# Layer ends of a two-block network: sums of deviations beside the gate, tiles handed on one by one, modulation rows read in the last end

**Trace summary.** The page is one execution under the profiler, slowest core; times in us unless marked ns, Lnnn a source line. Parts: engine busy times, 40 slices in busy tenths (PEclk is TensorE's granted clock), DMA queues, the critical chain, the costliest instruction groups (busy, mean ns, idle before and its releaser), DMA issues.

```text
span 3422.0 us, 41844 instructions
## 1 busy us (share of the span) xinstructions
PE 3025.3 (88%) x17994; PEld 2499.8 (73%) x17994; DVE 1625.9 (48%) x2528; ACT 985.9 (29%) x1506; POOL 84.6 (2%) x131
## 2 busy tenths in 40 slices
PE   7987787899977969999987789999999999876899
PEld 7973476777767958887744468887888878773898
DVE  4675253167765653332435343333433243675464
ACT  3312231122233332222324432222222223223443
POOL 0012100000000000000000000000000000000000
PEclk9998898989998989999988899999999999887999
DMA  5549842323424432223210022223222233100353
GB/s 202 178 134 327 251 143 93 124 99 124 146 85 143 146 106 89 96 84 101 104 62 1 1 74 99 95 81 109 86 98 76 97 115 123 37 29 1 101 176 131
DMA packets 63640, 373.59 MB, mean 109 GB/s; under 512 B 11336, under 2 KB 12840, under 8 KB 28576
## 3 DMA queue, kind: packets, MB, share of 16 engines
q1 hardware_dynamic: 53744, 350.77, 30.1%
q0 software_dynamic: 7376, 19.62, 2.0%
q10 hardware_dynamic: 2336, 0.52, 0.1%
HBM read 365.16 MB, written 3.29 MB: 108 GB/s over the span
## 4 chain that ended last, share of the span: by engine, by line
PE 82%; DVE 10%; DMA 4%; ACT 3%; issue 1%; POOL 0%; DVEq 0%; ACTq 0%; POOLq 0%
PE bank L275 18%; PE bank L277 18%; PE bank L276 18%; PE bank L1224 3%; DMA ring<-in_ada_s 3%; PE bank L800 2%; PE bank L2118 2%; PE bank L2613 2%; PE bank L2606 1%; PE bank L582 1%; PE bank L2141 1%; PE bank L1312 1%; DVE st L2173 1%; DVE w_lo L262 1%; PE bank L291 1%; PE bank L1300 1%
## 5 line engine op out<-in xcount | busy, mean ns | idle before, releaser
L262 DVE TENSOR_TENSOR w_lo<-ring,w_hi 128x1024 fp32r<-128x1024 f32 (+3 forms) x527 | 571.6, 1092 | 704.2 <-ACT w_hi L254 702.9
L275 PE MATMUL bank<-x_hi,w_hi 128*128 128x256 f32 (+1 forms) x2480 | 840.6, 339 | 58.8 <-DVE x_lo L341 36.9
L276 PE MATMUL bank<-x_lo,w_hi 128*128 128x256 f32 (+1 forms) x2480 | 836.1, 337 | 0.0
L277 PE MATMUL bank<-x_hi,w_lo 128*128 128x256 f32 (+1 forms) x2480 | 836.0, 337 | 0.0
L254 ACT CAST w_hi<-ring 128x1024 fp32r<-128x1024 f32 (+3 forms) x527 | 490.6, 941 | 899.7 <-PE bank L277 799.7
L275 PEld LDWEIGHTS bank<-x_hi,w_hi 128*128 128x128 f32 x2480 | 473.1, 191 | 114.5 <-issue 24.3
L277 PEld LDWEIGHTS bank<-x_hi,w_lo 128*128 128x128 f32 x2480 | 473.1, 191 | 49.5
L276 PEld LDWEIGHTS bank<-x_lo,w_hi 128*128 128x128 f32 x2480 | 473.2, 191 | 49.1
L275 PE MATMUL bank<-u_hi,w_hi 128*128 128x512 f32 (+1 forms) x704 | 258.8, 368 | 3.1 <-DVE w_lo L262 3.0
L277 PE MATMUL bank<-u_hi,w_lo 128*128 128x512 f32 (+1 forms) x704 | 255.3, 363 | 0.0
L276 PE MATMUL bank<-u_lo,w_hi 128*128 128x512 f32 (+1 forms) x704 | 255.2, 363 | 0.0
(11 more groups left out here) (528 smaller groups left out, 3891.8 us busy)
## 6 DMA issues: line engine op xcount, KB each, us to landing
ring<-in_ada_s SPq DMA_DIRECT2D x40, 1024.0 KB, 10.9
ring<-in_conv_in SPq DMA_DIRECT2D x32, 1024.0 KB, 4.9
ring<-in_ada_r SPq DMA_DIRECT2D x32, 1024.0 KB, 5.1
ring<-in_f00a SPq DMA_DIRECT2D x22, 1024.0 KB, 4.9
ring<-in_f01a SPq DMA_DIRECT2D x22, 1024.0 KB, 5.0
ring<-in_f10a SPq DMA_DIRECT2D x22, 1024.0 KB, 5.0
ring<-in_f11a SPq DMA_DIRECT2D x22, 1024.0 KB, 5.0
ring<-in_ple SPq DMA_DIRECT2D x32, 640.0 KB, 3.9
```

Source lines behind the costliest of these rows:

```text
L262: dve.tensor_tensor(fr(lo[:, 0:w]), self.ring[:, c % NS, at:at + w], hi[:, 0:w], SUB).then_inc(*self.lo_done.up())
L275: pe.matmul(out, wh, xh, start=start and k == 0, stop=False)
L276: pe.matmul(out, wh, xl, start=False, stop=False)
L277: mm = pe.matmul(out, wl, xh, start=False, stop=stop and end)
```

**Timings so far.**

| what | value |
| --- | --- |
| median of 3 runs | 3419.7 us (3415.87 to 3420.67) |
| the profiled execution's own time | 3423.29 us |
| its span in the trace | 3422.0 us |
| granted clock of TensorE, mean | 0.933 |
| TensorE (PE) busy | 3025.3 us, 88% |
| VectorE (DVE) busy | 1625.9 us, 48% |
| ScalarE (ACT) busy | 985.9 us, 29% |
| chain that ended last | PE 82%, DVE 10%, DMA 4%, ACT 3% |
| of it, DMA of `ada_s` chunks | 3% |

**Task.**

```python
ALPHA = (2 * DEPTH) ** 0.25
# first block, layer l; y is the mixer's output before its projection
r = ALPHA * h + y @ w_out
r = r + sigmoid(r @ ple_gate[l]) * (p[l] @ ple_proj[l])
h = layer_norm(r, ln_g[l], ln_b[l])

def layer_norm(h, g, b, eps=1e-5):
    mu = h.mean(-1, keepdims=True)
    var = square(h - mu).mean(-1, keepdims=True)
    return (h - mu) * rsqrt(var + eps) * g + b

# second block, layer l
mod_x = split(silu(c) @ ada_w[l] + ada_b[l], 9)        # the same for the context
x = x + 0.5 * gate * swiglu(modulate(rms_norm(x, g), shift, scale), w1, w3, w2)
```

**Patch.** Four things change. In `tail` the sums run beside the gate: the first tile's mean over its 128 features is subtracted from all tiles, each tile's sum and sum of squares are added in quarters (each quarter of the tokens on its own 32 rows) while later tiles are gated, and the variance is the mean square less the squared mean. The normalised tiles are finished one by one (VectorE multiplies, ScalarE adds the bias) and raise `xt`, for which the next layer waits by tile; its first weights are rounded before that. Rounding of `y` and `x` goes by tiles or halves, with the first two products interleaved by tile. Of the `ada` rows four instead of five are made in the state-space layer; eight chunks move to the last round of the RWKV layer, two between its steps instead of one. The rows are read and turned in the fourth layer's `tail`, and the context is loaded there. In the second block the root's reciprocal is brought back by 32-row matmuls into four banks, and the last tile's square is taken in two halves.

```diff
-ADA_SSM = 5
+ADA_SSM = 4
 def multiply_pair(self, outs, p, nk, x, ready):
-        pe.wait_ge(*self.lo_done.at(p + 2))
         for k in range(nk):
             pe.wait_ge(*ready(k))
...
+                if k == 0:
+                    pe.wait_ge(*self.lo_done.at(p + c + 1))
 def conv_layer(m, l):  # tensor
-        pe.wait_ge(*s.x_ready.at(2))
+        m.multiply_pair(bank[0:2], p0, KT, x_at, lambda k: x.x_ready.at(k + 1))
...
+def rest_tile(m, up, rounded, hi, lo, x, k):
+    m.nc.vector.wait_ge(*rounded.at(k + 1))
+    m.nc.vector.tensor_tensor(fr(lo[:, k, :]), x[:, k, :], hi[:, k, :], SUB).then_inc(*up.up())
 def tail(...):  # tensor
-        pe.wait_ge(*s.y_ready.at(2))
-        for i in range(KT):
+        m.multiply_pair(bank[0:2], p0, KT, y_at, y_in)
+        for i in range(2, KT):
             m.multiply(bank[i], p0 + i, KT, y_at)
         pe.wait_ge(*s.r_ready.at(KT))
+        if ada:
+            ada.tensor()
         for i in range(KT):
-            if i >= 4:
-                pe.wait_ge(*s.gated.at(i - 3))
-            m.multiply(bank[i % 4], g0 + 2 * i, KT, r_at)
-            m.multiply(bank[4 + i % 4], g0 + 2 * i + 1, 2, p_at)
-        pe.wait_ge(*s.gated.at(KT))
-        for k in range(KT):
-            mm = pe.matmul(bank[0], m.ones, R2[:, k, :], start=k == 0, stop=k == KT - 1)
-        mm.then_inc(*n.mean.up())
-        pe.wait_ge(*n.sq.at(1))
-        for k in range(KT):
-            mm = pe.matmul(bank[1], m.ones, sq[:, k, :], start=k == 0, stop=k == KT - 1)
-        mm.then_inc(*n.var.up())
+            if i >= 3:
+                pe.wait_ge(*s.gated.at(i - 2))
+            m.multiply(bank[i % 3], g0 + 2 * i, KT, r_at)
+            m.multiply(bank[4 + i % 3], g0 + 2 * i + 1, 2, p_at)
+            if i == 1:
...
+                pe.wait_ge(*s.gated.at(1))
+                pe.matmul(first_bank, m.ones, dev[:, 0, :], start=True, stop=True).then_inc(*n.first.up())
+                pe.wait_ge(*n.first_out.at(1))
+            for k in (range(2) if i == 2 else range(i - 1, i) if i > 2 else ()):
+                both_sums(k)
+        both_sums(KT - 1)
+        pe.wait_ge(*n.mean.at(1))
+        bring_quarters(m, pick, m.low4[:, :, 0:w], em).then_inc(*n.mean_back.up())
+        pe.wait_ge(*n.rstd.at(1))
+        bring_quarters(m, pick, m.high4[:, :, 0:w], rs).then_inc(*n.rstd_back.up())
+        if follow:
+            follow.tensor()
+    def both_sums(k):
+        pe.wait_ge(*dev_at(k))
+        mm = sum_quarters(m, sums, dev[:, k, :], k == 0, k == KT - 1)
...
+        pe.wait_ge(*n.sq.at(k + 1))
+        mm = sum_quarters(m, squares, R[:, k, :], k == 0, k == KT - 1)
 def tail(...):  # scalar
-        act.wait_ge(*n.dev.at(1))
-        act.activation(sq, dev, ACT.Square).then_inc(*n.sq.up())
+        square(KT - 1)
         act.wait_ge(*n.rstd_in.at(1))
         act.activation(rs, rs, ACT.Sqrt).then_inc(*n.root.up())
+        for k in range(KT - 1):
+            act.wait_ge(*n.z.at(k + 1))
+            act.activation(X[:, k, :], dev[:, k, :], ACT.Identity, bias=m.col("ln_b", 8 * l + k)).then_inc(*m.xt.up())
+            if follow and k:
+                follow.scalar(k - 1)
 def tail(...):  # vector
+            if i >= 2:
+                dve.tensor_tensor(R[:, i, :], R[:, i, :], first, ADD).then_inc(*V.did())
...
-        dve.scalar_tensor_tensor(dev, bc(bank[0], KT), -1.0 / D, R2, MUL, ADD).then_inc(*n.dev.up())
-        dve.wait_ge(*n.var.at(1))
-        dve.tensor_scalar(rs, bank[1], 1.0 / D, LN_EPS, MUL, ADD).then_inc(*n.rstd_in.up())
+        dve.scalar_tensor_tensor(rs, squares[:, 0:w], 1.0 / D, e2, MUL, SUB).then_inc(*n.rstd_in.up())
+        dve.wait_ge(*n.mean_back.at(1))
+        centre(0)
         dve.wait_ge(*n.root.at(1))
-        dve.reciprocal(rs, rs).then_inc(*V.did())
-        dve.wait_ge(*V.done())
-        dve.tensor_tensor(dev, dev, bc(rs, KT), MUL).then_inc(*V.did())
-        dve.wait_ge(*V.done())
+        dve.reciprocal(rs, rs).then_inc(*n.rstd.up())
+        centre(4)
+        dve.wait_ge(*n.rstd_back.at(1))
         for k in range(KT):
-            op = dve.tensor_scalar(X[:, k, :], dev[:, k, :], m.col("ln_g", 8 * l + k),
-                                   m.col("ln_b", 8 * l + k), MUL, ADD)
-        op.then_inc(*m.finished.up())
+            one = parts(dev[:, k:k + 1, :])[:, 0]
+            dve.scalar_tensor_tensor(one, one, m.col("ln_g", 8 * l + k), m.high4[:, :, 0:w], MUL, MUL).then_inc(*n.z.up())
+            if follow and k >= 2:
+                follow.vector(k - 2)
 def ssm_layer(m, l):  # tensor; 32 ada chunks instead of 40
-        pe.wait_ge(*m.finished.all())
...
+                if i == 0:
+                    pe.wait_ge(*m.tile(k))
 def rwkv_layer(m, l):  # tensor, two places in each step of the rounds
-                    ada_tensor(m, ada, 1)
+                    ada_tensor(m, ada, 1 if more else 2)   # more = i < ROUNDS - 1
 def bring_quarters(m, pick, out, x):
     for q in range(4):
-        mm = m.nc.tensor.matmul(out[:, w * q:w * q + w], m.pick[:, q, :], x[:, 0:w], start=True, stop=True)
+        rows = slice(32 * q, 32 * q + 32)
+        mm = m.nc.tensor.matmul(out[:, q, :], pick[rows, :], x[rows, 0:out.shape[2]], start=True, stop=True)
 class Norm:  # vector
-        m.rest_w(p1)
         dve.wait_ge(*g.brought.at(1))
...
+            if i == 3:
+                m.rest_w(p1)
```

More of the change, by code:

```diff
@@ L186, in __init__ @@
         self.stage_size = self.room.end - self.room.at
-        self.bank = [es.enter_context(nc.psum_tensor(f"bank{k}", [P, 512], F32)) for k in range(8)]
+        psum = es.enter_context(nc.psum_tensor("psum", [P, 8, 512], F32))
+        self.bank = [psum[:, k, :] for k in range(8)]
+        self.low4, self.high4 = psum[:, 0:4, :], psum[:, 4:8, :]
         self.chunk, self.part, self.first_chunk, self.first_part = [], [], {}, {}
@@ L234, in col, with tile @@
         return self.cols[:, at:at + 1]
+    def tile(self, k):
+        return self.xt.at(k + 1) if k < KT - 1 else self.last_tile
     def plan(self, names, hi, lo):
@@ L367, in tail_room @@
     b.p_hi, b.p_lo = (r(2, T, name=n) for n in ("p_hi", "p_lo"))
+    b.end = r.at
     return b
@@ L374, in conv_layer @@
     r = m.stage()
-    b = tail_room(r)
-    at = r.at
+    follow = m.follow if l else ConvInput(m, tail_room(r), True)
+    b = follow.b
+    r.at = at = b.end
     U = [r(T + 2) for _ in range(2)]
     hs, sz, cv = ([r(T) for _ in range(2)] for _ in range(3))
-    m.plan([f"conv_in{l}", f"out{l}", f"ple{l}"], b.w_hi, b.w_lo)
+    if l == 0:
+        m.plan([f"conv_in{l}", f"out{l}", f"ple{l}"], b.w_hi, b.w_lo)
     p0 = m.first_part[f"conv_in{l}"]
     kofs = 24 * (l // 3)
-    s = m.signals(act="x_rounded h z", dve="x_ready edge u_done y")
+    s = m.signals(act="h z y_rounded", dve="edge u_done y y_ready")
+    x = follow.s
     bank = [k[:, 0:T] for k in m.bank]
@@ L390, in tensor @@
                 pe.wait_ge(*s.y.at(i - 1))
-            for q in range(4):
+            for q in range(0 if i else 2, 4):
                 m.multiply(bank[4 * (i % 2) + q], p0 + 4 * i + q, KT, x_at)
     def scalar():
[L395 to L399, removed]
+        if l == 0:
+            m.round_w(p0)
+            m.round_w(p0 + 1)
+            for k in range(KT):
+                follow.scalar(k)
         for i in range(KT):
@@ L410, in scalar @@
             act.activation(sz[e], bank[4 * e + 3], ACT.Silu).then_inc(*s.z.up())
+            if i:
+                round_tile(m, s.y_rounded, s.y.at(i), b.y_hi, H[:, :, T:N], i - 1)
+        round_tile(m, s.y_rounded, s.y.at(KT), b.y_hi, H[:, :, T:N], KT - 1)
     def vector():
-        if l:
-            dve.wait_ge(*m.finished.all())
+        if l == 0:
+            m.rest_w(p0)
+            m.rest_w(p0 + 1)
+            for k in range(KT):
+                follow.vector(k)
         for e in range(2):
             dve.memset(U[e][:, 0:2], 0.0).then_inc(*s.edge.up())
-        m.rest_w(p0)
-        m.rest_w(p0 + 1)
-        m.rest_x(s.x_ready, s.x_rounded, b.x_hi, b.x_lo, H[:, :, 0:T], KT)
         for i in range(KT):
@@ L444, in conv_layer, with __init__, scalar, vector @@
     vector()
-    m.retire(s)
+    m.retire(s, x)
     r.at = at
-    tail(m, l, b, r, ahead=True, before=s.y.all())
-def tail(m, l, b, r, ahead=False, before=None, order=None):
+    last = s.y_ready.all()[1]
+    y_ready = [(s.y_ready.sem, last - KT + 1 + k) for k in range(KT)]
+    tail(m, l, b, r, y_ready=y_ready, before=s.y.all(), follow=FirstNorm(m) if l else None)
+class ConvInput:
+    def __init__(self, m, b, loaded=False):
+        self.m, self.b, self.loaded = m, b, loaded
+        self.s = m.signals(act="x_rounded", dve="x_ready")
+    def scalar(self, k):
+        if not self.loaded:
+            self.m.nc.scalar.wait_ge(*self.m.tile(k))
+        self.m.nc.scalar.copy(fr(self.b.x_hi[:, k, :]), self.m.H[:, k, 0:T]).then_inc(*self.s.x_rounded.up())
+    def vector(self, k):
+        rest_tile(self.m, self.s.x_ready, self.s.x_rounded, self.b.x_hi, self.b.x_lo, self.m.H[:, :, 0:T], k)
```

(218 more changed lines are left out.)

124 lines of the change are left out of this document (51 added, 73 removed).

**Predicted.** TensorE was taken to bound the kernel almost everywhere, but not where the change acts. The terms, 53 + 11 + 3 + 20 - 9 = 78 us off 3419.7, led to a forecast of 3345 us, range 3318 to 3383.

**Effect.** Change in run time: -1.4%.

The changed kernel takes 3371.76 us (median of 4 runs, 3371.2 to 3372.3) against 3420.18 us for the kernel before on the same chip: a ratio of 0.9858, 95% interval 0.9844 to 0.9871, or 48.4 us less. That is clear of noise, but 1.4% is under the 2% from which a change counts as faster here. The profiled execution took 3372.18 us, its span is 3370.8 us, and the mean granted clock 0.938 (0.933 before).

What follows compares the result with a forecast made beforehand.

Steps and rivals of the forecast that it cites:

- the ends: Ends of the first block's four layers: savings of 16 us at the third, 17 fourth, 12 second, 8 first; 53 together.
- the moved chunks: Eight ada chunks leave the DMA-bound state-space layer, 20 us saved, for the RWKV layer's last round, 9 us lost there.
- the rounding: Rounding by tiles at the start and before the output projections: claimed to save 11 us.
- the second block's norms: Changed norms in the second block: claimed to save 3 us.
- The sums beside the gate: Seven of eight tiles summed while the gate runs: about 3.5 us of TensorE per end, with room on VectorE.
- The strongest way to the other side: Longer VectorE queue stretches every gate by 15 us, last round's chunks wait 30 us for DMA: 3430 us; slower 0.03.

**Why the prediction was right, and where it was wrong.**

The time lies in the range that was forecast, 27 us above its point of 3345. A gain of 1.4% is clear of noise but under the 2% from which a change counts as faster, so the chance of 0.95 for faster was too high. Of the sum of 78 us the traces show about 51: the ends gave 62 in place of 53, the moved chunks 10 in place of 11, the rounding lost 19 in place of gaining 11, and the second block's norms gave nothing in place of 3. That one term missed by 30 us and the time stayed in the range is due to the range's width and to the ends, which gave more than was asked; that part is luck.

**The main cause of the outcome** is the shorter ends of the first block's four layers: from the end of the output projection to the next stage's first matmul they fell by 11.4, 16.8, 16.1 and 18.1 us, 62 us of the 83 that were won in all, before losses of 32. The forecast had 53 there. A little of the excess is given back at once: the RWKV layer's first 32 small matmuls, which now run at the pace of VectorE's mixing by tiles, take 10.2 us in place of 9.2. What went is the chain of passes over whole tensors. At the end of layer three it was 28.4 us from the last gate product to the next layer's first matmul (means 3.7, deviations 2.3, squares 1.9, variances 5.4, then 0.4, 0.4 and 1.8 for the root, two passes of 2.3 and 2.7, and 5.7 for the next layer's rounding), and it is 8.15 us now: 20.2 us less, of which the longer gate takes 4.1, and the 16.1 of this end are left. No run put the old passes back; that they carry the gain is read from the two traces. Two parts that look like the point of the change are not what carries this: with the next layer waiting for the last tile the kernel took 3372.3 us against 3371.8, and with all sums taken behind the gate, in place of beside it, it took 3355.5.

**The sums beside the gate** were said to cost TensorE about 3.5 us per end, a price to be paid because TensorE is busy 29.0 of 30 us there. The price was about right: the gates grew by 4.1 us each, 2.9 of it for the sums and 1.1 for the first tile's mean, which the forecast left out. But it bought nothing. Taken behind the gate the same sums lengthened the end by nothing, since TensorE idles there for the 2.2 us in which ScalarE does the last Sigmoid, a table load and the last square; the gates fell by 2.9 us each, 11.7 in all, and the kernel by 16 us.

**Eight chunks out of the state-space layer**: forecast 20 us saved there and 9 lost in the last RWKV round; the traces show 18.5 and 8.2, and with the chunks put back the kernel took 3381.1 us, 9.3 more. This was right, and in the main for its reason: the stage runs at 298 to 325 GB/s with a DMA share of 0.95 and more, and the last round, already at 256 GB/s, went to 395 and a DMA share of 0.99. The eight chunks gave back less than the 26 us that they take to load at 325 GB/s, which the forecast had allowed for: without them the stage runs at 298.

**The step that failed** is "rounding by tiles at the start and before the output projections gives 11". It gave 2 at the start and cost 21 in the two convolution layers, and these 30 us are as much as the gap between the 78 us of the sum and the 48 measured. What it could remove was the 4.4 us that TensorE waited, in the kernel before, between each convolution's products and the output projection. VectorE's rest of a finished y tile was queued ahead of its work for the current tile, and it waits for a rounding that ScalarE does only after the fourth product of that turn. So VectorE stood for 38.8 us in the first convolution, the rest of the next weights came late, and TensorE waited 1.45 us in six turns of each layer and 4.0 us just after the start of each of these output projections, with a granted clock of 0.89 over the projection. With that one instruction moved to the end of its turn, nothing else changed, the kernel took 3340.4 us: the convolution's products fell from 105.1 to 94.2 us (94.0 before the change), the projection of layer four from 29.8 to 23.2 (25.7 before). Against the kernel before the two layers are then 2.0 and 8.0 us shorter, and with the 2 at the start that is 12 us, near the 11 of the forecast. So the term was sound, and the place of one instruction in VectorE's queue was not. The forecast gave no working for its 11 us; of VectorE it says that it has room, and that of the gate (17.2 of 30 us busy). In the convolution there was room too by busy time (58 of 94 us, before). What it left out is the new wait from one in-order queue to the other, which a busy time does not show.

**The second block's norms**, 3 us in the sum, gave nothing: that block is 1.5 us longer in the profiled execution (2152.1 us), and in the variants of the changed kernel, where its program is the same, it took 2147.1 to 2151.6. No run took this part of the change back, so its worth is not settled.

**The strongest way to the other side**, that longer gates (15 us each) and a last round that waits for DMA (30 us) eat up the gains, was seen in kind and not in size: 4 us per gate, and 8 in the round.

**What to carry to other kernels.**

When an operation is put into an in-order queue early, ask what its wait waits for, and what stands behind it in the queue: here a 0.43 us instruction, put a few lines too early in VectorE's queue, held an engine that had been 62% busy in that stretch before the change, and cost about 31 us. Before work is moved beside a full engine, look whether that engine idles a little later anyway; work placed in that gap was free, beside the gate it cost 2.9 us an end. And a stage whose DMA engines are busy nearly all of the time is shortened by bytes moved elsewhere, if the stage that takes them has rate to spare; here the last round, at 256 GB/s before, gave back almost half (8.2 of 18.5 us).

**What the runs showed of the hardware.**

On the short chain at the end of layer three a load of ScalarE's function table is the longest single piece: 1.283 us, as at each of the four ends, between the last Sigmoid and the last square. It starts 0.02 us after the Sigmoid, and the next instruction 0.01 us after it. The Trainium skill, "ScalarE: Activation LUTs", section "What ACT_TABLE_LOAD costs", gives about 1283 ns for the load, and the trace agrees; it adds a drain of about 1.38 us for every switch, which these four places do not show; here the measurement decides.

A wait of 4.0 us just after the start of the output projection of layer four came with a granted clock of 0.89 over that projection, with TensorE at 1.2 GHz for 6.8 us of it. Without the wait, in the kernel with the one rest moved, it was 1.00, and the projection, 23.3 us of busy time against 26.0, was shorter by more than the wait itself (29.8 to 23.2 us). The kernel before waited 4.4 us ahead of the same projection, and its granted clock there was 0.88.
